# GpSimd sums the rows of sixteen adaptation tiles in place of twelve, and the fourth feed-forward has two adaptation visits

## What was changed

Tiles 32 to 47, not 36 to 47, go through GpSimd. TensorE's third gathering therefore holds eight tiles. The fourth feed-forward keeps two of its four adaptation visits, and the four places where TensorE takes rows of sums are listed anew.

```diff
 ADA_AT = {...
-          ("ffn2", 1): {1: 2, 3: 2, 5: 2, 7: 2}}
+          ("ffn2", 1): {5: 2, 7: 2}}
 SUMS_AT = {("ffn1", 0): {},
-           ("ffn2", 0): {13: 36},
-           ("ffn1", 1): {4: 40, 18: 44}, ("ffn2", 1): {}}
+           ("ffn2", 0): {10: 32},
+           ("ffn1", 1): {2: 36, 12: 40, 20: 44}, ("ffn2", 1): {}}
...
-                n = 12
+                n = 8 if g == 2 else 12
...
-                    a, n = 36, 3
+                    a, n = 32, 4
...
-                    m = mm(ps[7][rows, 256:512], c_strip(k, i), w[:, k, :], i == 0 and k < 4, i == 11 and k >= 4)
+                    m = mm(ps[7][rows, 256:512], c_strip(k, i), w[:, k, :], i == 0 and k < 4, f in (11, 23, 31) and k >= 4)
...
-                    m = mm(ps[7][32 * i:32 * i + 32, 256:512], ones_strip((a - 36) // 4), row_sum(a + i),
+                    m = mm(ps[7][32 * i:32 * i + 32, 256:512], ones_strip((a - 32) // 4), row_sum(a + i),
...
-                if f + 2 < 36:
+                if f + 2 < 32:
                     act.dma_start(ada_buf(f), a["w_ada"][f + 2]).then_inc(*ada_in[f % 2].tick(f + 2))
-                if f % 12 == 11:
+                if f in (11, 23, 31):
...
-                    if f >= 40:
+                    if f >= 36:
                         pool.wait_ge(*product["row sums", f // 4 * 4 - 1])
...
-                    sum_rows(range(36, 48))
+                    sum_rows(range(32, 48))
```

## What the kernel has to compute

```python
def ada_chunks(cvec, w, b):              # w: 1024 x 6144 for each layer
    m = jax.nn.silu(cvec) @ w + b
    return jnp.split(m[..., None, :], 6, axis=-1)

def second_block(x, c, ctx, c_ctx, w_ada, ...):
    ...
    for layer in range(DEPTH):           # DEPTH = 2
        sh_m, sc_m, gt_m, sh_f, sc_f, gt_f = ada_chunks(c, w_ada[layer], b_ada[layer])
        csh_m, csc_m, cgt_m, csh_f, csc_f, cgt_f = ada_chunks(c_ctx, w_ada[layer], b_ada[layer])
        ...

def first_block(x, ...):
    for l in range(DEPTH):
        x = x + 0.5 * swiglu(rms_norm(x, ffn1_norm[l]), ffn1_gate[l], ffn1_up[l], ffn1_down[l])
        ...                              # mixer
        x = x + 0.5 * swiglu(rms_norm(x, ffn2_norm[l]), ffn2_gate[l], ffn2_up[l], ffn2_down[l])
    return rms_norm(x, final_norm)
```

## Where the time went without the edit

| what | value |
|---|---|
| median of 3 runs | 1933.57 us (1932.45 to 1934.78) |
| profiled execution's own time | 1930.5 us |
| its span | 1928.7 us |
| TensorE (PE) busy | 1884.9 us, 98% |
| VectorE (DVE) busy | 1281.4 us, 66% |
| ScalarE (ACT) busy | 916.3 us, 48% |
| GpSimd (POOL) busy | 251.0 us, 13% |
| mean granted TensorE clock | 0.996 |

### One profiled run, no edit

The page is one execution under the profiler, slowest core; times in us unless marked ns, Lnnn a source line. Parts: engine busy times, 40 slices in busy tenths (PEclk is TensorE's granted clock), DMA queues, the critical chain, the costliest instruction groups (busy, mean ns, idle before and its releaser), DMA issues.

```text
span 1928.7 us, 28546 instructions
## 1 busy us (share of the span) xinstructions
PE 1884.9 (98%) x11806; PEld 1621.3 (84%) x11806; DVE 1281.4 (66%) x1658; ACT 916.3 (48%) x1289; POOL 251.0 (13%) x174
## 2 busy tenths in 40 slices
PE   7999989999999999999999999999999999979998
PEld 6888969888888888888889878988888889679997
DVE  5776796776677768777664464755554367757774
ACT  5334565334533455633464265533433255755553
POOL 0000007842756600000000110000000000000000
PEclk9999999999999999999999999999999999999999
DMA  7775537776577642776452221323222313025452
GB/s 280 262 267 213 177 124 264 275 267 226 197 257 288 220 173 94 280 276 248 154 186 88 109 78 66 110 89 119 88 94 103 106 69 129 15 88 175 175 196 88
DMA packets 50960, 323.78 MB, mean 168 GB/s; under 512 B 5472, under 2 KB 9744, under 8 KB 12816
## 3 DMA queue, kind: packets, MB, share of 16 engines
q1 hardware_dynamic: 39024, 270.09, 38.9%
q10 hardware_dynamic: 10080, 39.28, 5.4%
q0 software_dynamic: 1728, 12.58, 1.7%
HBM read 320.86 MB, written 1.07 MB: 167 GB/s over the span
## 4 chain that ended last, share of the span: by engine, by line
PE 85%; DVE 9%; ACT 3%; issue 2%; DMA 0%; ACTq 0%; DVEq 0%
PE ps L553 83%; DVE s_wl L1937 3%; ACT s_wh L1266 1%; DVE s_tmp L2036 1%; DVE s_big L2228 1%; PE ps L906 1%; DVE s_xx L1937 1%; PE ps L763 0%; PE ps L740 0%; DVE s_tmp L2054 0%; ACT s_big L1436 0%; DVE s_tmp L2450 0%; DVE s_X L2426 0%; DVE s_X L2123 0%; DVE s_big L2059 0%
## 5 line engine op out<-in xcount | busy, mean ns | idle before, releaser
L553 PE MATMUL ps<-s_xx,s_wh 128*128 128x512 f32 (+1 forms) x3328 | 895.8, 347 | 11.2 <-DVE s_wl L2007 9.9
L1937 DVE TENSOR_TENSOR s_wl<-s_raw,s_wh 128x2048 fp32r<-128x2048 f32 x213 | 492.2, 2312 | 289.9 <-ACT s_wh L1266 289.7
L553 PE MATMUL ps<-s_xx,s_wl 128*128 128x256 f32 (+1 forms) x2208 | 668.5, 303 | 0.4 <-DVE s_xx L2453 0.4
L553 PEld LDWEIGHTS ps<-s_xx,s_wh 128*128 128x128 f32 x3328 | 579.7, 190 | 98.4 <-DVE s_wl L2007 10.3
L1266 ACT ACTIVATE s_wh<-s_raw 128x2048 fp32r<-128x2048 f32 x213 | 403.9, 1906 | 113.3 <-PE ps L553 105.9
L553 PEld LDWEIGHTS ps<-s_xx,s_wl 128*128 128x128 f32 x2208 | 419.1, 190 | 19.5 <-issue 2.7
L553 PE MATMUL ps<-s_wh,s_hl 128*128 128x512 f32 (+1 forms) x608 | 232.0, 382 | 1.6 <-DVE s_tmp L2036 0.8
L553 PE MATMUL ps<-s_wh,s_hh 128*128 128x512 f32 (+1 forms) x608 | 230.1, 378 | 0.0
L553 PE MATMUL ps<-s_wl,s_hh 128*128 128x512 f32 (+1 forms) x608 | 229.9, 378 | 0.0
L553 PE MATMUL ps<-s_wh,s_xx 128*128 128x256 f32 x928 | 178.9, 286 | 0.0
L1380 ACT ACTIVATE s_tmp<-s_tmp 128x512 f32<-128x512 f32 x44 | 27.8, 632 | 298.4 <-DVE s_tmp L2054 298.4
(11 more groups left out here) (234 smaller groups left out, 1848.3 us busy)
## 6 DMA issues: line engine op xcount, KB each, us to landing
s_raw<-in_ffn_down SPq DMA_DIRECT2D x44, 1024.0 KB, 4.8
s_raw<-in_w_up SPq DMA_DIRECT2D x44, 1024.0 KB, 4.8
s_raw<-in_ffn_gate SPq DMA_DIRECT2D x43, 1024.0 KB, 4.8
s_raw<-in_ffn_up SPq DMA_DIRECT2D x43, 1024.0 KB, 4.8
s_big<-in_w_ada ACTq DMA_DIRECT2D x34, 1024.0 KB, 6.4
s_raw<-in_w_down SPq DMA_DIRECT2D x22, 1024.0 KB, 4.7
s_raw<-in_w_in SPq DMA_DIRECT2D x18, 1024.0 KB, 4.8
s_X<-in_w_ada POOLq DMA_DIRECT2D x12, 1024.0 KB, 7.0
```

What stands on the lines that cost most here:

```text
L553: return pe.matmul(o, lhsT, rhs, start=start, stop=stop, skip_group_check=True)
L1937: dve.tensor_tensor(wide(wl, u), raw[:, u % SLOTS, :].rearrange("p (k n) -> p k n", k=8), f32(wide(wh, u)), SUB).then_inc(*w_low.tick(u))
```

## Expected

TensorE was taken to bound the kernel: 1933.6 us less 3.6 of removed work plus a 45 us wait for GpSimd's last rows gave 1975 us, 8 times in 10 between 1960 and 1995.

## Measured

Change in run time: +2.0%.

The kernel got slower, from 1933.0 to 1971.9 us (medians of four runs each): 1.0198 times, 95% interval 1.0183 to 1.0212, which is 38.9 us more. The profiled execution after took 1969.9 us, its span is 1968.1 us (before: 1928.7).

The account below looks back on a forecast made before the run.

Parts of the forecast that it names:

- TensorE bounds the kernel and waits for almost nothing, so a new wait counts in full: Whole kernel: TensorE is busy 98% of the span; time changes by work taken from it plus any new wait.
- Takes at 449, 548, 649 and 693 us: TensorE's four visits for row sums, placed by 5.5 us a weight tile between the earlier visits at 569.81 and 682.16.
- The fifth tile waits for the first take; the ninth is ready at 549 us: GpSimd's supply: the fifth tile's sum comes at 449, the ninth 100 us later, just behind its visit.
- The twelfth near 640 us, in time for the third take: GpSimd's supply: at 30.7 us a tile from the ninth, the twelfth stands near 640 us, in time.
- The sixteenth at 738 us, as the last tiles go faster once TensorE stands; a wait of 45 us: Last take: TensorE comes at 693; rows due 724 to 764, set at about 738 as the last two tiles are quick.
- The removed work gives 3.6 us: TensorE: four adaptation tiles removed give 4.3 us, one more visit of the row sums costs 0.64 us.
- The rival: GpSimd, with DMA demand eased, takes 22 us a tile, sixteenth at 693: 1930 us; chances 0.07 faster, 0.04 within 0.2%.

## Review

### Why the prediction was right

The prediction was 1975 us, from 3.6 us of removed work and a wait of 45 us; measured were 1971.9 us, with a wait of 35.1 us.

**The main cause** is that TensorE, in program order, reaches the last of its four takes of row sums at 697.3 us and stands 35.1 us until GpSimd's sixteenth row is there. (GpSimd makes one row of sums for each adaptation tile; four rows fit, and TensorE takes them four at a time at set places in its program.) It is shown: with the last four tiles left out of GpSimd's work, and all else as changed, the kernel took 1931.3 us (0.9993 of before, 0.9981 to 1.0004). GpSimd is late for two reasons. One is the hand-over: the first take stood at 451.3 us, and GpSimd, ready at 407.6, waited 44.5 us for it. With all sixteen tiles kept and the first three takes placed so that GpSimd never waits, the last wait fell to 3.7 us and the kernel took 1939.9 us; with the first take alone moved, the wait went to the second take (40.4 us) and the kernel took 1962.3 us. The other is its pace: in the run where it never waits, sixteen tiles at 26.1 us each need 418 us, and between GpSimd's start at 285.1 and the last take at 699.5 lie 414. That run was still 7.2 us slower than the kernel before. Part of this is the 3.7 us wait and some 3.4 us at half clock behind it; but in its profile TensorE was 5.7 us late already ahead of the wait (a matmul at 682.73 us before stands at 688.46), and the cause of that is not shown.

Step by step:

- *TensorE bounds the kernel and waits for almost nothing, so a new wait counts in full.* Held. The chain that ended last now begins behind the wait, and nothing of the 35.1 us is won back: steps of the fourth feed-forward start 41.9 us later than before at its beginning.
- *Takes at 449, 548, 649 and 693 us.* Measured 451.3, 549.3, 652.9 and 697.3 (the start of the wait). The last two are 4 us later than worked out. Matmul by matmul, TensorE is 3.6 us behind the profile before ahead of the wait (686.27 for 682.73 us), and three places make this up. From 290 to 294 us the granted clock was at half, where it was full before: 1.4 us. Around 325 us it lost 0.7 us, most of it a wait of 0.5 us for VectorE. And 1.5 us is a new wait for VectorE at 644.6 us, ahead of the third feed-forward's down product; it is there too with the last four tiles left out of GpSimd's work (1.5 us), and not before. The first two lie ahead of the first take; whether the change causes any of the three is not shown.
- *The fifth tile waits for the first take; the ninth is ready at 549 us.* The wait is there; the ninth row came at 557.0. The stretch from the fifth to the ninth tile, taken over from before at 100 us, measured 105.
- *The twelfth near 640 us, in time for the third take.* It came at 635.4, in time.
- *The sixteenth at 738 us, as the last tiles go faster once TensorE stands; a wait of 45 us.* This is the mis-sized term: 35.1 us. The rows came at 732.3, 5.7 us sooner, and TensorE arrived 4.3 us later. The prediction had 724 us at 25 us a tile and 764 at 30.7 (a wait of 31 to 71 us, where it says 70) and set 738 between them without a price for the quick tiles; from load to load the fifteenth took 715.38 - 697.97 = 17.4 us.
- *The removed work gives 3.6 us.* With the last four tiles left out of GpSimd's work, which takes the wait away, the gain was 1.4 us, from 3.7 us of gain to 0.8 us of loss by its interval: the full 3.6 us was not shown. In the profile the fourth feed-forward does win it back: its steps run 41.9 us behind before at its beginning and 37.8 us at its end, 4.1 us for four adaptation tiles priced at 4.3; the profiles of the three other runs with these visits removed give 4.1 to 4.2. Behind it the time to the end lengthens again, to 39.4 us, most of it in TensorE's waits for VectorE at 1176 to 1184 us (2.0 us, before 0.9).
- *Not in the sum:* TensorE's slow clock behind the wait, about 2.6 us, worked out from eleven matmuls that took 4.7 us (733.41 to 738.08) where 0.23 us each would have made 2.5, and from the take itself, 1.08 us for 0.64.

In the profiles the sum closes: 3.6 us of lateness ahead of the wait, 35.1 of wait, 0.6 for the fourth take and 2.6 of slow clock make the 41.9 us at the start of the fourth feed-forward, which become 37.8 at its end and 39.4, the difference of the spans, at the end of the kernel. So the mechanism was right, but the closeness of 1975 to 1971.9 us is in part luck: a wait 10 us too long, against 2.6 us of clock, 3.6 us of lateness ahead of the wait, and a gain that did not fully show. The rival, in which GpSimd works at 22 us a tile and is in time, did not occur: while the others worked it took 21 to 30 us a tile, mostly over 24.

GpSimd speeds up when VectorE falls silent. In GpSimd's timeline of the changed kernel (start us, us, engine, line, operation), the eight multiplications of one tile read, first with VectorE at work and then with it silent:

```profile
645.88 13.78 POOL L2764 TENSOR_SCALAR s_X<-s_X,s_big 128x256 f32<-128x256 f32 x8 [6.76 <-DMA s_X<-in_w_ada]
...
703.28 7.21 POOL L2764 TENSOR_SCALAR s_X<-s_X,s_big 128x256 f32<-128x256 f32 x8 [4.71 <-DMA s_X<-in_w_ada]
```

That is 13.78 against 7.21 us. The weight loads stop in the same stretch, but the traces part the two. These three windows of the changed kernel lie each within a single multiplication (us, then busy us and instructions of TensorE, its weight loads, VectorE, ScalarE and GpSimd, then the granted clock, the DMA share and GB/s):

```profile
372.02:374.90 2.88, 2.88 (x17) 2.48 (x17) 2.88 (x3) 1.68 (x1) 2.88 (x1) 1.00 0.00 0
516.75:517.58 0.83, 0.83 (x7) 0.74 (x6) 0.83 (x3) 0.81 (x2) 0.83 (x1) 1.00 0.00 0
645.89:646.79 0.90, 0.90 (x6) 0.74 (x5) 0.00 (x0) 0.90 (x1) 0.90 (x1) 1.00 0.99 419
```

The first multiplication took 3.0 us with the DMA engines still and VectorE busy throughout, for 2.2 us of it with a split of weights; the second took 0.9 us with the DMA engines still and VectorE busy throughout, but with instructions of which one input lies in PSUM (`s_xx<-ps,s_vec,s_xx`) and no split; the third took 0.9 us with VectorE silent and the DMA engines at 0.99. Over all five traces, 70 multiplications with VectorE silent and the DMA share above 0.6 took 0.92 us on average, and 28 with both silent 0.91. So VectorE's splits set GpSimd's pace in the multiplications, and not the loads. This agrees with the Trainium skill, "GPSIMD Engine Reference", section Specifications, which says that GpSimd shares its interfaces to the on-chip memory with VectorE and contends with VectorE instructions that read two inputs from it. VectorE's splitting of weights is such an instruction (`s_wl<-s_raw,s_wh`).

### What to carry to other kernels

Work moved from the bounding engine to an idle one is worth the time it took there only if the idle engine delivers by the deadline, so lay its whole supply, tile by tile and with the waits for full buffers, against the moment of each take before counting the gain. With few buffers, a late take early in the sequence holds up all that follows: moving three takes, with no work removed, brought 1971.9 down to 1939.9 us. That is still not under the 1932.7 us of the kernel before; a last take placed some us later was not run. A take in an in-order stream should stand behind the latest supply that the rows show, or not be made there at all.

### What the runs showed of the hardware

TensorE's clock can cost something after a short wait too. With the takes moved, TensorE stood for 3.66 us and then ran at half clock. The windows of that run (columns as above) show the granted clock:

```profile
699.00:703.00 4.00, 0.50 (x3) 0.07 (x1) 3.24 (x2) 0.31 (x1) 3.92 (x2) 1.00 0.34 143
703.00:707.00 4.00, 3.84 (x16) 2.62 (x17) 0.00 (x0) 0.00 (x0) 0.28 (x3) 0.57 0.73 266
707.00:730.00 23.00, 22.88 (x165) 21.40 (x164) 15.18 (x23) 13.15 (x23) 0.00 (x0) 1.00 0.20 77
```

Its matmuls behind the wait are spaced as in its TensorE timeline:

```profile
704.96 0.63 PE L553 MATMUL ps<-s_wh,s_hh 128*128 128x512 f32 x1
705.39 0.63 PE L553 MATMUL ps<-s_wh,s_hl 128*128 128x512 f32 x1
...
708.13 0.39 PE L553 MATMUL ps<-s_wh,s_hl 128*128 128x512 f32 x1
708.36 0.39 PE L553 MATMUL ps<-s_wl,s_hh 128*128 128x512 f32 x1
```

0.43 us apart at first, and 0.23 us a little later. The two levels are 1.2 and 2.4 GHz; the Trainium skill, "TensorE: Matmul & The Clock Gate", Part 1 (the HAM clock gate), says that the array drops to half rate after it has been idle, and both waits here agree: 3.66 us of idling was followed by some 3.4 us at half clock, 35.1 us by some 5.5 us.

Not every idle stretch was followed by it. The same two windows of the kernel before and, below, of the changed kernel read:

```profile
286.00:291.00 5.00, 2.99 (x44) 1.50 (x40) 5.00 (x14) 3.67 (x4) 0.55 (x2) 1.00 0.90 333
291.00:294.40 3.40, 3.40 (x34) 3.17 (x27) 3.15 (x8) 1.97 (x4) 3.40 (x4) 1.00 1.01 398
...
286.00:291.00 5.00, 3.06 (x43) 1.41 (x38) 5.00 (x15) 3.67 (x4) 0.34 (x2) 0.97 1.01 424
291.00:294.40 3.40, 3.40 (x21) 3.02 (x16) 3.16 (x7) 1.97 (x4) 3.40 (x3) 0.54 0.95 347
```

TensorE was busy for about 3 of the 5 us in both, and only in the changed kernel did its clock then stand at 0.54, with 21 matmuls in 3.4 us for 34.
